# Multiplying the identity on TensorE in four of its waits

## The diff under test

A new helper, `keep_busy(o, n)`, multiplies the 128x128 float32 identity by itself n times into a part of PSUM that nothing reads. It is called in four places of TensorE's program: 8 times behind the turn of the first parameters, ahead of the first dense layer; 7 times in the chunk with index 4 (the first that has a single z block), behind `chunk_products` of the next chunk and ahead of the wait for `u_rows_v` and `u_rows_a`; and 10 times behind each of the two `post_squares`. No wait and no other instruction changes.

```diff
@@ -149,6 +149,7 @@
 
         Z_EARLY, Z_CHUNK = 2, (2, 2, 2, 2, 1, 1, 1, 3)
         Z_FIRST = list(itertools.accumulate(Z_CHUNK, initial=Z_EARLY))
+        FIRST_SINGLE = Z_CHUNK.index(1)
 
         DVE_TAPS = (3, 4, 4, 4, 4)
         DVE_EARLY = CONV_TAPS - sum(DVE_TAPS)
@@ -2264,6 +2265,11 @@
                 return pe.transpose(o, i, ident[0:n, 0:n])
 
 
+            def keep_busy(o, n):
+
+                for _ in range(n):
+                    mm(o, ident[:, :], ident[:, :], start=True, stop=True, skip_group_check=True)
+
             for i in range(BANKS):
                 pe.nop().then_inc(sem("block_done"), 1)
             pe.wait_ge(sem("const_ready"), 1)
@@ -2275,6 +2281,7 @@
                     ins.then_inc(sem("x_turned"), 1)
             pe.wait_ge(sem("par_first"), 16 * n_pieces(range(1)))
             turn(pb[1][:, 0:P], par_tok[:, 0, :]).then_inc(sem("par_turned"), 1)
+            keep_busy(pb[2][:, 0:P], 8)
 
             def first_sums():
                 pe.wait_ge(sem("const_ready"), 2)
@@ -2492,6 +2499,8 @@
                 if c == LN_VAR:
                     pe.wait_ge(sem("ln_act"), 1)
                     feature_sums(pb[5][:, 0:T], slot(U)).then_inc(sem("ln_var"), 1)
+                if c == FIRST_SINGLE:
+                    keep_busy(pb[5][:, T:T + P], 7)
                 pe.wait_ge(sem("u_rows_v"), c + 1)
                 pe.wait_ge(sem("u_rows_a"), c + 1)
                 if c + 1 < NCHUNK:
@@ -2529,9 +2538,11 @@
                 mm(pb[7][:, 0:T], ones[:, :], sub[:, KC - 1, :], start=False, stop=True).then_inc(sem("osum_done"), 1)
 
             post_squares(0)
+            keep_busy(pb[6][:, 0:P], 10)
             pe_layer(pe, L["up0"], x_hi, x_lo, "x_lo_ready", X_BASE[1], spread=lambda: norm_sums(1))
             pe_layer(pe, L["down0"], act_hi, act_lo, "act_lo_ready", 0)
             post_squares(1)
+            keep_busy(pb[6][:, 0:P], 10)
 
 
             def narrow_product(w, n, nth):
```

## What the kernel has to compute

```python
# first block
h = rms_norm(x, pre_mix_norm)
p_r, p_k, p_v, p_c, z_rwkv, z_conv = split(h @ w_in)
y_rwkv = rwkv7_time_mix(h, p_r, p_k, p_v, ...)      # 16 heads of 64, a recurrence over time
y_conv = conformer_conv(p_c, ...)                   # 31 taps, layer norm, silu
merged = sigmoid(z_rwkv) * y_rwkv + sigmoid(z_conv) * y_conv
x = x + rms_norm(merged @ w_out, post_mix_norm)     # first post-norm
h = rms_norm(x, pre_ffn_norm)
f = (silu(h @ ffn_w_gate) * (h @ ffn_w_up)) @ ffn_w_down
x = x + rms_norm(f, post_ffn_norm)                  # second post-norm
# second block
x = x + mamba2_mixer(rmsnorm(x), ...);  x = x + conv_glu_ffn(rmsnorm(x), ...)
x = x + fox_attention(rmsnorm(x), ...); x = x + conv_glu_ffn(rmsnorm(x), ...)
return rmsnorm(x, final_norm_g)
```

## The kernel as it stood

| | |
|---|---|
| median of 3 runs | 1375.15 us (1375.1 to 1375.48) |
| the profiled execution's own time | 1374.88 us |
| its span in the profile | 1373.1 us |
| TensorE busy | 1327.1 us, 97% |
| VectorE, ScalarE, GpSimd busy | 995.9, 774.8, 116.3 us |
| TensorE's share of the chain that ended last | 89% |
| mean granted clock of TensorE | 0.983 |
| granted clock, 0 to 21 us (opening) | 0.84 |
| granted clock, 275.6 to 280 us (chunk loop) | 0.61 |
| granted clock, 391 to 400 us (first post-norm) | 1.00 |
| granted clock, 588 to 597 us (second post-norm) | 0.81 |

### Its profile

The page is one execution under the profiler, slowest core; times in us unless marked ns, Lnnn a source line. Parts: engine busy times, 40 slices in busy tenths (PEclk is TensorE's granted clock), DMA queues, the critical chain, the costliest instruction groups (busy, mean ns, idle before and its releaser), DMA issues.

```text
span 1373.1 us, 30059 instructions
## 1 busy us (share of the span) xinstructions
PE 1327.1 (97%) x12384; PEld 1265.6 (92%) x12384; DVE 995.9 (73%) x1636; ACT 774.8 (56%) x1353; POOL 116.3 (8%) x151
## 2 busy tenths in 40 slices
PE   7999999999999999999997999999999998999998
PEld 7998979889989999989995999999999788999986
DVE  5769998969876665584998768776575655887754
ACT  5596775559555444464669654444455555644443
POOL 3000000000002110000103002221000100122100
PEclk9999998999999999999999999999999999999999
DMA  7734611223636555545663355555565611555561
GB/s 237 212 117 155 185 64 34 76 83 104 204 124 191 183 189 190 181 146 155 200 214 94 107 184 164 185 183 190 174 180 182 187 62 62 184 184 183 172 211 62
DMA packets 197810, 212.70 MB, mean 155 GB/s; under 512 B 8972, under 2 KB 186924, under 8 KB 197564
## 3 DMA queue, kind: packets, MB, share of 16 engines
q1 hardware_dynamic: 195132, 201.46, 45.7%
q0 software_dynamic: 2464, 9.52, 2.4%
q10 hardware_dynamic: 96, 0.02, 0.0%
HBM read 209.33 MB, written 1.65 MB: 154 GB/s over the span
## 4 chain that ended last, share of the span: by engine, by line
PE 89%; DVE 6%; ACT 3%; issue 1%; DMA 0%; SPq 0%; DVEq 0%; ACTq 0%
PE pb L473 21%; PE pb L474 21%; PE pb L475 21%; PE pb L2428 2%; PE pb L2752 1%; PE pb L2753 1%; PE pb L2754 1%; PE pb L2264 1%; PE pb L2253 1%; PE pb L2372 1%; PE pb L2373 1%; PE pb L2374 1%; DVE pj L1690 1%; ACT pj L1299 1%; DVE w_lo L517 1%
## 5 line engine op out<-in xcount | busy, mean ns | idle before, releaser
L517 DVE TENSOR_TENSOR w_lo<-raw,w_hi 128x1024 fp32r<-128x1024 f32 (+2 forms) x384 | 468.7, 1224 | 134.5 <-ACT w_hi L511 133.5
L511 ACT ACTIVATE w_hi<-raw 128x1024 fp32r<-128x1024 f32 (+2 forms) x384 | 396.5, 1041 | 280.3 <-PE pb L475 219.3
L473 PE MATMUL pb<-x_hi,w_hi 128*128 128x256 f32 x1848 | 526.0, 285 | 3.0 <-DVE w_lo L517 2.8
L474 PE MATMUL pb<-x_lo,w_hi 128*128 128x256 f32 x1848 | 523.2, 283 | 0.0
L475 PE MATMUL pb<-x_hi,w_lo 128*128 128x256 f32 x1848 | 523.1, 283 | 0.0
L473 PEld LDWEIGHTS pb<-x_hi,w_hi 128*128 128x128 f32 x1848 | 355.0, 192 | 6.0 <-DVE w_lo L517 3.9
L474 PEld LDWEIGHTS pb<-x_lo,w_hi 128*128 128x128 f32 x1848 | 354.9, 192 | 0.2
L475 PEld LDWEIGHTS pb<-x_hi,w_lo 128*128 128x128 f32 x1848 | 354.9, 192 | 0.0
L766 POOL TENSOR_TENSOR sub<-sub,rstd 128x256 f32<-128x256 f32 x66 | 71.8, 1102 | 574.1 <-ACT sub L1159 574.1
L473 PE MATMUL pb<-act_hi,w_hi 128*128 128x256 f32 x392 | 110.9, 283 | 0.0
L475 PE MATMUL pb<-act_hi,w_lo 128*128 128x256 f32 x392 | 110.9, 283 | 0.0
(11 more groups left out here) (369 smaller groups left out, 2290.2 us busy)
## 6 DMA issues: line engine op xcount, KB each, us to landing
raw<-in_ffn_w_up_dram SPq DMA_DIRECT2D x55, 1024.0 KB, 5.1
raw<-in_w_in_dram SPq DMA_DIRECT2D x28, 1024.0 KB, 5.2
raw<-in_ssd_w_in_dram SPq DMA_DIRECT2D x20, 1024.0 KB, 5.3
raw<-in_ffn_w_down_dram SPq DMA_DIRECT2D x16, 1024.0 KB, 5.1
raw<-in_fox_w_in_dram SPq DMA_DIRECT2D x16, 1024.0 KB, 5.7
raw<-in_ffn_w_down_dram SPq DMA_DIRECT2D x16, 896.0 KB, 5.0
raw<-in_ffn_w_gate_dram SPq DMA_DIRECT2D x11, 1024.0 KB, 5.3
raw<-in_ssd_w_out_dram SPq DMA_DIRECT2D x8, 1024.0 KB, 5.5
```

The source lines that it names most:

```text
L473: pe.matmul(o, w_hi[m][:, k, :], hi[:, k0 + k, :], start=first and k == 0, stop=False)
L474: pe.matmul(o, w_hi[m][:, k, :], lo[:, k0 + k, :], start=False, stop=False)
L511: act.activation(piece(ly, u, w_hi[m], nk, m), raw_piece(ly, u, s, nk, m), ACT.Copy).then_inc(sem("w_hi_ready"), 1)
L517: dve.tensor_tensor(piece(ly, u, w_lo[m], nk, m), raw_piece(ly, u, s, nk, m), piece(ly, u, w_hi[m], nk, m).bitcast(F32), ALU.subtract).the ...
```

## A guess before measuring

TensorE was taken to bound the kernel, busy for 97% of the span; the terms 1.1 + 0.7 + 0.6 = 2.4 us gave 1372.6 us, expected between 1370.4 and 1374.9 us.

## Measured

New time over old: 0.9972, so close to no change.

With the change the kernel took 1370.6 us (median of 10 runs, 1366.15 to 1371.8), the kernel before 1375.57 us (10 runs, 1370.43 to 1376.79). The ratio is 0.9972, with a 95% interval of 0.996 to 0.9985: 3.9 us faster by that ratio, while the means of the ten runs lie 5.1 us apart and the medians 5.0. Measured again beside 35 runs of the kernel before, the ratio was 0.9978 (0.9963 to 0.9992).

The account below looks back on a forecast made before the run.

Parts of the forecast that it names:

- Opening: Ahead of the first dense layer: full clock lets the first norm's squares' sum come earlier; about 1.1 us of 2 kept.
- State product: Chunk 4, at 277 us: half clock for about 3.4 us prevented, worth 1.0 to 1.4 us, counted as 0.7.
- The doubt about the small products: Behind the wait in chunk 4: small products may lose the clock all the same, so only 0.7 us counted.
- Post-norms: Behind the second post-norm, first product at half clock (0.55 us): gain 0.6 us; the first kept its clock: nothing.
- The additions fit under their waits: At all four places: ten multiplications take 2.2, eight 1.8, seven 1.5 us, each under its wait; not at half clock.
- The forecast's way to a slower kernel: Chunk loop and attention, moved in time, lose two or three more half-clock stretches: 1378.5 us; chance of slower 0.07.

## Looking back

### Why the direction and the time were right, and the sum behind them was not

**Main cause.** The kernel is 3.9 us faster because TensorE spends less time at 1.2 GHz once two kinds of wait are filled with wide multiplications: the one ahead of the state product in the recurrence's chunk 4, and those behind the two post-norms. About half of the gain was found right behind these waits, 1.3 us for each kind; the rest lies elsewhere and was not traced. A least-squares fit, which gives each place one effect and adds them up, over 168 executions (77 of the kernel before, 91 of seven combinations of the places, with a mean for each of the three comparisons) gives, as the effect of each on the time: state product's place -2.9 us (standard error 0.5), both post-norms -2.5 us (0.45), opening +0.8 us (0.45). With the state product's place alone the kernel took 1368.93 us, with the post-norms alone 1370.98 us, with the opening alone 1374.64 us, beside 1374.66 us before. By the means, the state product's place alone gave 4.3 us and the post-norms alone 2.9 us, and both without the opening 5.4 us; that this is less than their sum is within the noise.

**That it is the clock.** In 160 executions of nine kernels the span follows the time at half clock, worked out as 2 x (1 - mean granted clock) x span: 0.31 us of span for each microsecond at half clock, with a correlation of 0.93. The 67 executions of the unchanged kernel among them give 0.32 us and 0.89, so this is no effect of the edits. The same kind of fit on the time at half clock, over 148 of them (without the thin products), gives 9.0 us less for the state product's place (standard error 1.4) and 7.4 us less for the post-norms (1.3). At 0.31 us each that is 2.8 and 2.3 us, the gains that the times show. Multiplications only 4 columns wide, in the same places and number and, outside the opening, nearly as long on TensorE (2.29 us for twenty instructions against 2.39 us), gave 1374.0 us: no gain, with half clock behind the state product and both post-norms.

**Opening: forecast 1.1 us, from an earlier squares' sum of the first norm; not found in the time.** The mechanism was read rightly: GpSimd's squares hold the first norm. In five profiles with the products in the opening the squares' sum came at 23.88 to 24.06 us (mean 23.97); in four without, at 24.34 to 24.84 us (mean 24.63). That is 0.7 us in the mean, and the 24.84 us that the forecast used were the latest of the four. But the total does not show it: the opening alone gave ratio 1.0001, and leaving out the opening alone gave the fastest kernel, 1367.38 us. What takes the 0.7 us back is open. In two of five profiles with it the clock was half at 130 us, which cost 1.8 us, and in none without it. In the mean of the profiles that is 0.7 us, as much as the opening gains, but two cases are too few to call it the cause. The fit on the time at half clock points the same way: with the opening filled the total is unchanged (0.1 us less, standard error 1.3), though a stretch of 6.8 us at the start is gone. That is no proof, since at least one profile does not count the slow opening in its clock.

**State product: forecast 0.7 us, measured 2.9 us.** This term was mis-sized most. The forecast took the half-clock stretch of 3.4 us in a single profile as what is at stake, and discounted it because the small products behind the wait might lose the clock all the same. From the products on chunk 4's state to the layer norm's sums TensorE took 16.42, 16.47, 18.06 and 18.89 us in four profiles without the addition, and 15.40, 15.43, 16.42, 16.50 and 16.92 us in five with it: 1.3 us less in the mean. Without it the clock fell there in each of the four profiles, for 3.4, 3.4, 6.8 and 10.2 us; with it, in two of five not at all and in three for 3.4 us. One profile without it had a second stretch at 308 us, which cost 3.0 us. The rest of the 2.9 us was not found at this place. The doubt about the small products was right for three profiles of five.

**Post-norms: forecast 0.6 us for the second and nothing for the first, measured 2.5 us for both.** The forecast put the first at nothing, as it had kept its clock. That held for the execution in the profile, not for the kernel: in four profiles without the additions the first post-norm cost 0.0, 0.0, 0.8 and 1.0 us more than at full clock, and the second 0.7 to 1.2 us. With them the clock was full behind both in all five. That accounts for 1.3 us; the other 1.2 us were not found at these places.

**The additions fit under their waits: right for three places, not for the opening.** Forecast 1.8 us in the opening, 1.5 us in chunk 4 and 2.2 us at each post-norm; 16, 14 and 20 instructions took 2.29, 1.83 and 2.39 us with their drain. In chunk 4 and at the post-norms the work behind still waited for its operands. In the opening the sixteen took 1.95 to 2.90 us in five profiles, and in four of them the first product followed with no wait, at 12.01 to 12.24 us, against 11.87 to 12.04 us in four profiles without them. This small delay did not reach the squares' sum, which waited for GpSimd.

**The forecast's way to a slower kernel, more half-clock stretches in later stages that are moved in time: its mechanism is real, its direction is not fixed.** Half-clock stretches did come and go in places that nothing touched: one appeared at 130 us (+1.8 us), and those at 1120 to 1160 us shrank (-3.6 us in the first pair of profiles). The profile of the kernel before was a dear one there: of nine other profiles eight spent 1.5 us or more less at 1117 to 1135 us, that of the kernel with the opening alone filled among them. Over many executions such stretches make much of the spread, 1368.66 to 1378.79 us for the kernel before. How much of the gain that was not found at the filled waits comes by this way is open.

**So the total came near (1372.6 forecast, 1370.6 measured) with errors that offset each other, which is luck:** an opening that gives nothing, and two terms that were about four times too small.

The Trainium skill, in "TensorE: Matmul & The Clock Gate", Part 1, says that what watches TensorE's activity is not reset when a kernel starts, so that the same kernel shows different numbers of slow products from run to run. The traces agree that it varies; what is reset they do not show. The full change, run twice with a profile, had half clock for 37.0 us in one and for 20.7 us in the other, and spans of 1369.7 and 1364.6 us.

### What to carry to other kernels

Where TensorE's clock falls behind short waits, read what is at stake there from several profiles or from many timed runs: one profile shows one draw, and a wait that kept its clock in it may lose it in the next. Filling such a wait paid here where the filler was wide enough to keep the clock and short enough to end before the operands arrived; time each place by itself and left out, since a place whose local gain is plain in the trace (the opening, 0.7 us) may give nothing in the total.

### What the runs showed of the hardware

- A wait of 2.2 to 2.6 us ahead of the state product had half clock behind it in four of four profiles. One of 2.6 us behind the first post-norm had it in two of four, with the same instructions there: it cost 0.0, 0.0, 0.8 and 1.0 us.
- Instructions that multiply the identity into 4 columns take nearly as long as those into 128 (2.29 and 2.39 us for twenty, so 0.11 and 0.12 us each), and they did not keep the clock.
- A microsecond at half clock cost 0.31 us of span; if TensorE alone set the pace it would be 0.5 us, as the same work takes half the time at full clock. In the opening a stretch of 6.8 us moved the squares' sum by only 0.7 us in the mean, as that waits for GpSimd. That such waits explain the difference everywhere is not shown.
